# The routed-expert loop of a MoE layer: 64-row blocks in pairs, two column groups of TensorE

**Profiler page.** The page is one execution under the profiler, slowest core; times in us unless marked ns, Lnnn a source line. Parts: engine busy times, 40 slices in busy tenths (PEclk is TensorE's granted clock), DMA queues, the critical chain, the costliest instruction groups (busy, mean ns, idle before and its releaser), DMA issues.

```text
span 1807.3 us, 20097 instructions
## 1 busy us (share of the span) xinstructions
PE 1646.2 (91%) x6519; PEld 1126.7 (62%) x6519; DVE 965.5 (53%) x1149; ACT 605.2 (33%) x732; POOL 468.1 (26%) x376
## 2 busy tenths in 40 slices
PE   6999899888999899998998986699999999999991
PEld 3556666543445788756887853466666766767660
DVE  1122255833222565525676453576767667676676
ACT  3333122222121122112320220355555555555552
POOL 0000145500011333310003005244443434344440
PEclk9999999898999899999999988799999999999996
DMA  7211002003121000006556303588999898879884
GB/s 312 74 47 38 32 2 92 0 8 121 67 76 63 19 12 12 1 24 230 183 193 234 136 35 140 183 276 294 329 329 335 322 335 287 275 261 334 289 291 152
DMA packets 53481, 291.14 MB, mean 161 GB/s; under 512 B 16730, under 2 KB 19778, under 8 KB 30904
## 3 DMA queue, kind: packets, MB, share of 16 engines
q1 hardware_dynamic: 31240, 257.98, 38.2%
q0 software_dynamic: 19296, 28.28, 6.5%
q10 hardware_dynamic: 2896, 4.20, 0.8%
HBM read 289.53 MB, written 39.96 MB: 182 GB/s over the span
## 4 chain that ended last, share of the span: by engine, by line
PE 39%; DMA 8%; DVE 6%; issue 3%; ACT 2%; POOL 2%; ACTq 0%; DVEq 0%; SPq 0%; POOLq 0%
PE ps L1004 8%; DMA arena<-in_w_gu 6%; PE ps L1182 6%; PE ps L1161 4%; PE ps L1163 4%; PE ps L1162 4%; PE ps L1604 3%; PE ps L1152 2%; PE ps L1007 2%; POOL slot_table L1387 1%; PE ps L1618 1%; DVE weight_parts_high L1171 1%; ACT weight_parts_high L1168 1%; PE ps L885 1%; PE ps L969 1%
## 5 line engine op out<-in xcount | busy, mean ns | idle before, releaser
L560 PE MATMUL ps<-arena 128*128 128x512 f32 (+1 forms) x736 | 296.1, 559 | 1.9 <-ACTq L523 1.9
L560 PEld LDWEIGHTS ps<-arena 128*128 128x128 f32 x736 | 140.5, 195 | 141.9 <-issue 136.1
L1182 PE MATMUL ps<-arena 128*128 128x512 f32 x480 | 215.9, 592 | 0.0
L1171 DVE TENSOR_TENSOR weight_parts_low<-arena,weight_parts_low 128x2048 fp32r<-128x2048 f32 x62 | 142.1, 2292 | 120.6 <-ACT weight_parts_low L1168 120.6
L1168 ACT CAST weight_parts_low<-arena 128x2048 fp32r<-128x2048 f32 x62 | 118.4, 1909 | 261.5 <-DMA arena<-in_w_gu 159.6
L1171 DVE TENSOR_TENSOR weight_parts_high<-arena,weight_parts_high 128x2048 fp32r<-128x2048 f32 x62 | 141.9, 2289 | 21.5 <-ACT weight_parts_high L1168 21.0
L632 DVE SCALAR_TENSOR_TENSOR arena<-ps,arena 128x511 f32<-128x511 f32 (+1 forms) x46 | 31.8, 691 | 221.5 <-ACT arena L604 221.5
L1434 POOL DMA_INDIRECT token_outputs<-arena x60 | 95.8, 1597 | 176.6 <-DVE arena L2114 168.8
L1182 PEld LDWEIGHTS ps<-arena 128*128 128x128 f32 x480 | 86.5, 190 | 86.1 <-issue 86.1
L885 PE MATMUL ps<-arena 128*128 128x256 f32 x512 | 120.2, 395 | 9.9 <-DVE arena L922 9.9
L1161 PE MATMUL ps<-weight_parts_low,rows_rounded 128*128 128x512 f32 x244 | 115.0, 471 | 8.2 <-DVE rows_rest L1190 6.4
(11 more groups left out here) (292 smaller groups left out, 2866.1 us busy)
## 6 DMA issues: line engine op xcount, KB each, us to landing
arena<-in_w_gu SPq DMA_DIRECT2D x53, 2048.0 KB, 11.3
arena<-in_w_down SPq DMA_DIRECT2D x52, 1024.0 KB, 7.2
arena<-in_w_in SPq DMA_DIRECT2D x30, 1024.0 KB, 4.8
arena<-in_ada SPq DMA_DIRECT2D x24, 1024.0 KB, 4.8
arena<-in_w_hy_out SPq DMA_DIRECT2D x4, 1024.0 KB, 4.8
arena<-in_w_ssm_out SPq DMA_DIRECT2D x4, 1024.0 KB, 4.8
arena<-in_w_o SPq DMA_DIRECT2D x4, 1024.0 KB, 5.5
arena<-token_outputs SPq DMA_DIRECT2D x8, 512.0 KB, 7.3
```

Source lines behind the costliest of these rows:

```text
L560: mm = nc.tensor.matmul(bank(g % 4)[:, 0:n], ring[:, item % RING, k, c * P:(c + 1) * P], hT[:, k, t0:t0 + n], start=(k == 0), stop=(k == K ...
L1171: return nc.vector.tensor_tensor(w_parts[half][:, 1], gu_w[:, u, half * (KD // 2):(half + 1) * (KD // 2), :], w_parts[half][:, 0].bitcast( ...
L1182: mm = nc.tensor.matmul(bank(5 + half), hhT[:, u, f, :], down_w[:, u, f, half * 512:(half + 1) * 512], start=(f == 0), stop=(f == 1))
```

**Starting point.**

| what | value |
|---|---|
| time, median of three | 1804.51 us |
| profiled execution: its time, and the span of its trace | 1809.12 us, 1807.3 us |
| TensorE busy | 1646.2 us (91%) |
| VectorE, ScalarE, GpSimd busy | 965.5, 605.2, 468.1 us |
| chain that ended last: TensorE, DMA, VectorE | 39%, 8%, 6% |
| gate/up weight loads | 53 of 2,048 KB, median 11.3 us from issue to landing |
| down weight loads | 52 of 1,024 KB, median 7.2 us |
| indirect adds of block outputs to DRAM | 60 |
| bytes of the indirect queue | 28.28 MB |

**Reference program.**

```python
D_MODEL, SEQ, N_EXPERTS, TOP_K, D_EXPERT = 1024, 512, 64, 6, 256

def swiglu(x, wg, wu, wd):
    return (jax.nn.silu(x @ wg) * (x @ wu)) @ wd

def routed_experts(xf, idx, w, e_gate, e_up, e_down):
    # rows (token, expert, weight) sorted by expert, each expert padded to whole blocks
    def expert_block(acc, blk):
        tok, wt, e = blk
        y = swiglu(xf[tok], e_gate[e], e_up[e], e_down[e])
        return acc.at[tok].add(y * wt[:, None]), None
...
def moe(h, p):
    idx, w = route(xf, p['router_w'], p['router_bias'])
    routed = routed_experts(xf, idx, w, p['e_w_gate'], p['e_w_up'], p['e_w_down'])
    shared = swiglu(xf, p['sh_w_gate'], p['sh_w_up'], p['sh_w_down'])
    return (routed + shared).reshape(b, l, d)
```

**Patch.** A block is now 64 rows. Two consecutive blocks, in general of different experts, form a pair: the first block's rows are columns 0 to 63 of the stationary operand and its results partitions 0 to 63, the second's columns and partitions 64 to 127. All products are plain f32. The weights of the second block are copied into a fixed buffer (gate/up by ScalarE, down by VectorE); those of the first are read where they were loaded, at an offset read from a table. Weights lie in five slots of 3 MB in the order of the experts that have rows; two are loaded during the routing, three when the tables are ready, and the rest as slots become free, gate/up when its own readers are through and down when its own are. Both token sums lie in one DRAM tensor of 1,024 rows. The routing computes the tables for this with more small VectorE operations. Some input loads share one semaphore, and the shared expert's weights are loaded earlier.

```diff
-MAX_BLOCKS = E + (L * TOPK - E) // P
+HB = P // 2
+MAX_BLOCKS = E + (L * TOPK - E) // HB
 NPAIR_IT = (MAX_BLOCKS + 1) // 2
+SLOTS, SLOT_LEN = 5, 3 * 2 * D
+PRELOADED = 2
...
-        def gate_up_half(pe, u, half):
-            w, last = w_parts[half], KD // 2 - 1
-            for k in range(KD // 2):
-                kk = half * (KD // 2) + k
-                nc.tensor.matmul(bank(u), x_round[:, u, kk, :], w[:, 0, k, :], start=(kk == 0), stop=False)
-                nc.tensor.matmul(bank(u), x_rest[:, u, kk, :], w[:, 0, k, :], start=False, stop=False)
-                mm = nc.tensor.matmul(bank(u), x_round[:, u, kk, :], w[:, 1, k, :], start=False,
-                                      stop=(half == 1 and k == last))
-            mm.then_inc(s_half, 1)
+        def gate_up(pe, u, p, off):
+            for k in range(KD):
+                if k % 4 == 0:
+                    pe.wait_ge(s_bgu, p * 2 + (k // 4 + 1))
+                nc.tensor.matmul(bank(u)[0:HB, :], xgT[:, u, k, 0:HB],
+                                 arena[:, bass.ds(off + (ring_at + k * 2 * DE), 2 * DE)],
+                                 start=(k == 0), stop=(k == KD - 1))
+                mm = nc.tensor.matmul(bank(u)[HB:P, :], xgT[:, u, k, HB:P], gu_b[:, k, :],
+                                      start=(k == 0), stop=(k == KD - 1))
+                if k % 4 == 3:
+                    mm.then_inc(s_half, 1)
...
-        def down(pe, u, half):
+        def down(pe, u, half, off):
+            cs = slice(half * 512, (half + 1) * 512)
             for f in range(2):
-                mm = nc.tensor.matmul(bank(5 + half), hhT[:, u, f, :], down_w[:, u, f, half * 512:(half + 1) * 512],
+                at = ring_at + KD * 2 * DE + f * D + half * 512
+                nc.tensor.matmul(bank(5 + half)[0:HB, :], hhT[:, u, f, 0:HB], arena[:, bass.ds(off + at, 512)],
+                                 start=(f == 0), stop=(f == 1))
+                mm = nc.tensor.matmul(bank(5 + half)[HB:P, :], hhT[:, u, f, HB:P], down_b[:, f, cs],
                                       start=(f == 0), stop=(f == 1))
             mm.then_inc(s_ym, 1)
...
+        def second_of(eng, p):
+            off = eng.value_load(table[0:1, bass.ds(p * 2 + (P + 1), 1)], min_val=0, max_val=(SLOTS - 1) * SLOT_LEN)
+            ready = eng.value_load(table[0:1, bass.ds(p * 2 + 1, 1)], min_val=1, max_val=E)
+            return off, ready
+        def copy_gu(off, half):
+            n = KD * DE
+            return nc.scalar.copy(gu_b.rearrange("p k n -> p (k n)")[:, half * n:(half + 1) * n],
+                                  arena[:, bass.ds(off + (ring_at + half * n), n)])
+        def copy_down(off):
+            return V.tensor_copy(down_b.rearrange("p f n -> p (f n)"),
+                                 arena[:, bass.ds(off + (ring_at + KD * 2 * DE), 2 * D)])
+        def copy_rows(u):
+            return nc.scalar.copy(xgT[:, u], ps[:, 3:5, :].rearrange("p b (k n) -> p (b k) n", k=4))
...
             for t in range(LT_):
+                if t == LT_ - 1:
+                    sp.wait_ge(s_xmm, 4 * LT_)
+                    load_gu(0, 0)
+                    load_down(0, 0)
                 sp.wait_ge(s_h2, t + 1)
                 sp.dma_start(h2_dram[t * P:(t + 1) * P, :], h2[:, t]).then_inc(s_h2st, 16)
...
+            load_gu(1, 1)
+            load_down(1, 1)
...
             sp.wait_ge(s_brow, 2)
+            sp.wait_ge(s_dst, LT_)
+            sp.wait_ge(s_shy, 2 * LT_)
...
+            for a in range(PRELOADED, SLOTS):
+                e = expert_at(a)
+                load_gu(a, e)
+                load_down(a, e)
+            for a in range(SLOTS):
+                sp.wait_ge(s_gul[a], 16)
+                sp.sem_inc(s_ready, 1)
+                sp.wait_ge(s_dnl[a], 16)
+                sp.sem_inc(s_dready, 1)
...
+            def stream(i, u):
+                a = i * SLOTS + u
+                with sp.If(a < active_n):
+                    first, second = free_after(a)
+                    e = expert_at(a)
+                    sp.wait_ge(s_half, first)
+                    sp.wait_ge(s_bgu, second)
+                    sp.sem_inc(s_pseen, 1)
+                    load_gu(u, e)
+                if not isinstance(a, int) or a - 2 >= SLOTS:
+                    with sp.If(a - 2 < active_n):
+                        first, second = free_after(a - 2)
+                        e = expert_at(a - 2)
+                        sp.wait_ge(s_ym, first)
+                        sp.wait_ge(s_bdn, second)
+                        sp.sem_inc(s_pseen, 1)
+                        load_down((u - 2) % SLOTS, e)
+                if not isinstance(a, int) or a - 1 >= SLOTS:
+                    with sp.If(a - 1 < active_n):
+                        sp.wait_ge(s_gul[(u - 1) % SLOTS], i * 16 + (16 if u >= 1 else 0))
+                        sp.sem_inc(s_ready, 1)
+                if not isinstance(a, int) or a - 3 >= SLOTS:
+                    with sp.If(a - 3 < active_n):
+                        sp.wait_ge(s_dnl[(u - 3) % SLOTS], i * 16 + (16 if u >= 3 else 0))
+                        sp.sem_inc(s_dready, 1)
...
-            with pe.Fori(0, NPAIR_IT) as i:
-                with pe.If(i < steps_n):
-                    for u in range(2):
...
+            with pe.Fori(0, NPAIR_IT // 2) as i:
+                for u in range(2):
+                    q = i * 2 + u
+                    with pe.If(q < pairs_n):
+                        with pe.If(q + 1 < pairs_n):
+                            off = slot_of(q + 1)
+                            ready = nc.tensor.value_load(table[0:1, bass.ds(q * 2 + 2, 1)], min_val=1, max_val=E)
+                            pe.wait_ge(s_xea, q + 2)
+                            pe.wait_ge(s_ready, ready)
+                            gate_up(pe, 1 - u, q + 1, off)
+                        pe.wait_ge(s_h, q + 1)
                         turn_hidden(pe, u)
+                        pe.wait_ge(s_xea, q + 2)
                         pe.wait_ge(s_xg[u], i * 16 + 32)
                         turn_rows(pe, u)
+                        off = slot_of(q)
+                        pe.wait_ge(s_hte, q + 1)
+                        ready = nc.tensor.value_load(table[0:1, bass.ds(q * 2, 1)], min_val=1, max_val=E)
+                        pe.wait_ge(s_dready, ready)
+                        pe.wait_ge(s_bdn, q * 2 + 2)
+                        pe.wait_ge(s_yea, q)
+                        down(pe, u, 0, off)
+                        pe.wait_ge(s_yeb, q)
+                        down(pe, u, 1, off)
...
+            def copy_second_gu(p):
+                off, ready = second_of(nc.scalar, p)
+                act.wait_ge(s_ready, ready)
+                for half in range(2):
+                    act.wait_ge(s_half, p * 2 + (half - 1))
+                    copy_gu(off, half).then_inc(s_bgu, 1)
...
+                    with act.If(q < pairs_n):
+                        with act.If(q + 2 < pairs_n):
+                            copy_second_gu(q + 2)
+                        act.wait_ge(s_xt, q + 3)
+                        copy_rows(u).then_inc(s_xea, 1)
+                        with act.If(q + 1 < pairs_n):
+                            act.wait_ge(s_half, q * 2 + 4)
+                            silu_gate(1 - u).then_inc(s_sg, 1)
+                        act.wait_ge(s_ym, q * 2 + 1)
                         act.wait_ge(s_sca[u], i * 16)
                         nc.scalar.copy(yo[:, u, 0:512], bank(5)).then_inc(s_yea, 1)
```

More of the change, by code:

```diff
@@ L242, in build @@
         sg = r.take(2, DE)
-        r = Region(ring_at)
-        gu_w = r.take(3, KD, 2 * DE)
-        down_w = r.take(3, 2, D)
+        dest_i = r.take(LT_ * TOPK, dtype=I32)
+        pad_tab = r.take(NBLK, 2, dtype=I32)
+        slots = r.take(NBLK, 2, dtype=I32)
+        slot_w = slots.bitcast(F32)
+        tokens = r.take(NBLK, dtype=I32)
+        sum_rows = r.take(NBLK, dtype=I32)
+        half_row = r.take(1, dtype=I32)
+        idx_g = r.take(2, 1, dtype=I32)
+        idx_s = r.take(2, 1, dtype=I32)
+        nstep = r.take(4, dtype=I32, parts=1)
+        table = r.take(5 * P, dtype=I32, parts=1)
+        assert r.at <= arena_len
+        assert ring_at + 3 * SLOT_LEN == phase_at
+        r = Region(ring_at + 2 * SLOT_LEN)
+        shared_gu = r.take(KD, 2 * DE)
+        shared_down = r.take(2, D)
         assert r.at <= phase_at
@@ L275, in build @@
         dest_k = r.take(LT_, TOPK)
[L276 to L286, removed]
+        nblk_i = r.take(E, dtype=I32)
+        active = r.take(E)
+        arank = r.take(E)
+        slot_k = r.take(LT_, TOPK)
+        pair_i = r.take(LT_, TOPK, dtype=I32)
+        pair_f = r.take(LT_, TOPK)
+        ecol = r.take(6)
+        jeff = r.take(2)
+        blocks_i = r.take(2, dtype=I32, parts=1)
+        small_i = r.take(2, dtype=I32)
+        small_f = r.take(4)
         assert r.at <= phase_at + 2 * KD * L, r.at
@@ L289, in build @@
         shg = r.take(2, L)
[L290 to L293, removed]
```

(132 more changed lines are left out.)

319 lines of the change are left out of this document (135 added, 184 removed).

**Predicted.** The prediction took the weight stream to bound the changed loop: from 1120 us, 548 us of loading to 1668, about 12 for the last pair, then 40 after the loop (1680 + 40) gave 1720 us, range 1675 to 1780.

**After the run.** New time over old: 0.9677, so faster.

The kernel now takes 1747.72 us (median of four, 1743.41 to 1749.42) against 1807.67 us for the kernel before in the same comparison: ratio 0.9677, 95% interval 0.965 to 0.9704, some 60 us or 3.2% less.

The account below looks back on a forecast made before the run.

Parts of the forecast that it names:

- TensorE as the bound before: Expert loop of the kernel before: TensorE 98 to 99% busy sets the pace, 10.03 us a block, sixty blocks about 600 us.
- Two column groups side by side: A pair's gate/up and down matmuls: 48 instructions on two column groups overlap, taking 10.8 us instead of 21.6 in turn.
- About 12 us a pair: Changed expert loop: 10.8 us of matmuls plus 1.3 us of transposes for each pair of 64-row blocks, 470 us in all.
- 39 pairs: Changed expert loop: 3,072 rows over about 52 loaded experts estimated to make 78 blocks of 64 rows, 39 pairs.
- TensorE then no longer bounds; the weights do: Changed expert loop: loading 183 MB of weights and rows at 334 GB/s takes 548 us, against 470 us of TensorE.
- The step from the last weights to the loop's end: End of the expert loop: the weight stream ends near 1668 us and the last pair adds about 12 us.
- Start near 1120 us: Weight stream of the expert loop: can start near 1120 us, when the tables are read, with five slots to run ahead.
- The strongest way to the slower side: Expert loop: column groups run in turn, 22.9 us a pair, 893 us for 39 pairs, end near 2100 us; slower given 0.10.
- Dropped work on other engines: ScalarE and VectorE: rounding and remainder passes go away; copies of the second expert's weights replace them and fit under 12 us.

**Why the prediction was right in its outcome and wrong about what sets the loop's end.**

The prediction was 1720 us in a range of 1675 to 1780, with a faster kernel as the likely outcome; 1747.7 us was measured, 3.2% less than before.

**What caused the gain.** TensorE sets the pace, before and after. Before, it took 60 blocks of 10.03 us; after, 41 pairs of 12.46 us. Between the first and the last row transpose the loop took 623.3 us before, and 519.0 us with the pairs when no weights had to be awaited: 104 us less. Waiting for weights gives 38 of these back (35 by the times: with the loop's weight loads left out the kernel took 1712.5 us). What remains is the 66 us by which the loop became shorter, less 2.5 us of a later start and 3 us more between the last row transposes and the final loads: 60 us. Of the 38 us, 25.3 are TensorE standing idle; the rest is that it needed 492.5 us for the work that took it 479.2 us without the waits, as its granted clock fell after a wait (0.50 from 1324 to 1329 us). That the pairs pay at all hangs on two things, each shown by a run. With both blocks' matmuls on the same column group, and the second block's results in another PSUM bank, a pair took 22.76 us and the kernel 2137.7 us. With each weight slot freed as a whole, its gate/up and down loads waiting for both sets of readers, the kernel took 1900.0 us, 152 us more than with separate freeing, though the matmuls stayed the same.

**TensorE as the bound before: right.** A block cost 10.03 us at 98 to 99% busy, and TensorE waited only 8.1 us for the engines that split rows and weights.

**Two column groups side by side: right.** This was read from a small projection earlier in the kernel, whose 32 instructions of 0.4 to 0.6 us started within 2.4 us. In the changed loop the groups' instructions start 0.01 us apart, and the pair's matmuls take half of what one group needs: 10.3 us against 20.6. The Trainium skill, in TensorEngine Tiling (Array Packing), Key Properties, states that tiles operate independently and can load weights and multiply in parallel; the trace agrees.

**About 12 us a pair: nearly, with two errors that offset one another.** Measured 12.46 us. An instruction was taken at 0.45 us and stepped at 0.43 us, so 24 steps are 10.3 us and not 10.8. Against that TensorE stands idle some 0.7 us ahead of down, which the profile puts to issue: 29.6 us over the loop. In the program two register reads stand there, and the wait is still 27.5 us with the loop's weight loads left out; that the reads cause it was not shown. The prediction allowed 10 to 20 us for such reads and longer routing arithmetic together, outside the price of a pair, and that was too little.

**39 pairs: two too few.** The row counts of the experts weren't in the trace, and the estimate from 60 blocks gave 78 half blocks; there were 41 pairs. Two pairs are 25 us.

**"TensorE then no longer bounds; the weights do": wrong.** This is the step that failed. It divided 183 MB by the 334 GB/s that the DMA engines had shown before at a share of 0.96, took the resulting 548 us for the loop, and let TensorE's 470 us vanish behind it. Two terms were off. The stream can run faster: 380 GB/s over 130 us and 400 GB/s over 40 us, at shares of 0.99 and 1.00. And TensorE needs 41 x 12.46 = 511 us, not 470. The step from the last weights to the loop's end failed with them. The stream was to end near 1668 us, with the last pair 12 us behind it. It did end about there, as its last load was issued at 1651.4 us, when such loads took 7 to 15 us to land, but the last row transposes came only at 1701.1 us, since TensorE still had the pairs of the filled slots to work through. So the stream bounds only in stretches, where most pairs need two new experts (14 experts loaded over 8 to 9 pairs from 1200 to 1330 us), and from 1330 to 1500 and from 1540 us to the end TensorE does. The loop costs TensorE's time plus the local waits, not the larger of two averages: 519 + 38 = 557 us. The forecast gave the loop 560 us (1120 to 1680), and that it came so near to 557 was luck: the too slow stream made up for the too light TensorE and for the missing waits.

**Start near 1120 us: 10 us late.** The table loads waited for all of the longer routing arithmetic and the shared expert; the three further slots were issued from 1130.4 us. It cost little, as the first row transposes ran at 1143.9 us, 2.5 us later than before.

**The strongest way to the slower side**, the groups in turn at 22.9 us a pair and about 2100 us, didn't occur; the run with both blocks on one column group took 22.76 us a pair and 2137.7 us, so its price was right.

**Dropped work on other engines.** The prediction gave it no time of its own, rightly. VectorE lost 323 us of busy time and ScalarE 113, but the kernel before with plain f32 products alone, on 128-row blocks and without the splitting passes, took 1869.8 us beside 1807.0: slower by 63 us, since a block then took TensorE 11.40 us instead of 10.03.

**What to carry to other kernels.**

Where TensorE bounds and blocks are half empty, two half blocks on two column groups cost about as much as one full block (12.46 us a pair here, against 11.40 us for a full block in plain f32 and 10.03 us with split products); count the blocks that vanish against the higher price of one pair, and take the pair's price from rows. When two resources lie close to one another, don't take the larger total: look for stretches in which the demand differs, add the local waits to the other's pace, and measure the ceiling of a stream where it is full, not where it is paced by its consumer. In a ring of buffers shared by early and late readers, free each part by its own readers: here a rule that waits for the later reader, and loads both parts together, put each load's 8 us of landing between one pair and the next and cost 152 us, more than the 60 us that the whole change had gained.

**What the runs showed that was not expected.**

- **The groups run ahead of one another.** With four gate/up matmuls (eight instructions) of one group placed ahead of four of the other, the second group's first instruction started 1.72 us after the first group's, ahead of three of the first group's own that precede it in the program. A pair took 14.43 us and the kernel 1801.8 us, where both blocks on one group took 22.76 and 2137.7.
- **A third limit lies at the same pace.** With half of the gate/up matmuls left out the kernel fell by only 25.5 us, to 1722.2 us. Where weights were not the limit, adds to the one DRAM tensor of token sums took 10.6 to 12.3 us each and started 11.7 to 13.3 us apart, about a pair's 12.46 us. The kernel before used two such tensors; after, each add waits for the one before. The Trainium skill, in DMA: Bandwidth & Descriptors, Rules for kernel authors, says that an accumulating DMA reads its destination and writes it later with nothing held in between, so that one to the same bytes must wait for the earlier one; no run here left the wait out.
- **The granted clock was lower where TensorE had gaps.** With half of gate/up left out it was 0.87 and 0.91 at 75 and 77% busy; in the loop before it was 1.00 at 98 to 99%. A row transpose then took 317 ns on average, where it took 280 ns in the kernel after. Less work on TensorE thus gave less than its instructions' time.
